# Modulation work of tile 1 in another order, and the pooling group of width 16 as pair sums on GpSimd and nine products on TensorE

### What does this kernel compute?

```python
mod = einsum('bd,de->be', silu(c), w_ada) + b_ada
sh1, sc1, ga1, sh2, sc2, ga2 = split(mod[:, None, :], 6, axis=-1)
h = _rms(x, g_pre1) * (1 + sc1) + sh1
u = einsum('btd,de->bte', h, w_in)              # xb | gb | pb
xc, new_conv = _causal_dwconv(xb, conv_buf, w_conv, b_conv)
hr, h_last = _rglru(xc, h0, w_a, b_a, w_i, b_i, lam)
lru_out = hr * gelu(gb)
# pooling: 4 groups of 128 channels, windows 2, 4, 8, 16
#   mean over the last w rows (fewer at the start of a prompt) minus the row itself
pz, new_pool = _multiscale_pool(pb, pool_buf, pos0)
pz = einsum('btgi,gij->btgj', pz.reshape(B, T, 4, 128), w_pool)
m = einsum('bte,ed->btd', concat([lru_out, pz * pool_scale]), w_out)
x = x + ga1 * _rms(m, g_post1)
h2 = _rms(x, g_pre2) * (1 + sc2) + sh2
... # the FFN with ga2
```

### What does the change do?

Modulation: part 3 is made after Q(1, 2) instead of after Q(1, 1), part 4 after W(0, 1) instead of after the first gates of tile 1, and G1 is spread after Q(1, 3) instead of after Q(1, 2). VectorE norms rows 0 and 1 of tile 2 one conv earlier, and evicts parts 3 and 4 later. The load of w_out is issued after the first cast of tile 1.

Pooling of width 16: GpSimd made four levels of sums, a scaling and a subtraction in f32, then TensorE one product. Now ScalarE evicts the group to bf16, GpSimd adds neighbouring rows once, and TensorE accumulates one product with the negated weights and eight with the weights over 16, at every second row. The first rows of the prompt get a small correction product, as the other groups had.

```diff
...
-        pzin = at("pzin", 116288, [128, TM], BF16)
...
+        ub = [at("ub0", 117312, [128, 1 + TM + 7], BF16), at("ub1", 118368, [128, 3 + TM + 5], BF16), at("ub2", 181920, [128, 7 + TM + 1], BF16), at("ub3", 179808, [128, 15 + TM + 1], BF16)]
+        wps = at("wps", 116288, [128, 4, 128], BF16)
+        wpn = at("wpn", 139648, [128, 4, 128], BF16)
...
+        up = at("up", 184256, [128, 15 + TM + 1], BF16)
-        extp = at("extp", 179808, [128, 528])
-        pAB = at("pAB", 184032, [128, 2, 528])
...
         def ada_bank(pi):
-            return {1: 4, 2: 6, 5: 4}.get(pi, 0)
+            return {1: 4, 2: 6, 4: 2, 5: 4}.get(pi, 0)
...
                 elif pi == 4:
-                    need(v_ada, 4)
+                    need(a_P, 8)
...
-                need(v_ada, {0: 1, 2: 5, 3: 5}[pi])
+                need(v_ada, {0: 1, 2: 4, 3: 4}[pi])
...
-                if g == 3:
-                    pe.matmul(ps[:, z_bank(k, g), 0:N], lhsT=wpool_sb[:, g, :], rhs=pzin[:, 0:N], start=True, stop=True).then_inc(p_Z, 1)
-                    return
                 TS = seqs(k)[2]
                 w = 2 ** (g + 1)
                 u3 = ub3(k, g)
+                if g == 3:
+                    need(g_pz, k + 1)
                 z3 = v3(ps[:, z_bank(k, g), 0:N], k)
                 pe.matmul(z3, lhsT=wpn[:, g, :], rhs=u3[:, :, w - 1:w - 1 + TS], start=True, stop=False)
-                for t in range(w if g else 1):
-                    ins = pe.matmul(z3, lhsT=wps[:, g, :], rhs=u3[:, :, t:t + TS], start=False, stop=(k > 0 and t == (w if g else 1) - 1))
+                taps = (0,) if g == 0 else range(0, 15, 2) if g == 3 else range(w)
+                src = up3(k) if g == 3 else u3
+                for t in taps:
+                    ins = pe.matmul(z3, lhsT=wps[:, g, :], rhs=src[:, :, t:t + TS], start=False, stop=(k > 0 and t == taps[-1]))
...
                 gates(k, 0)
                 if k == 0:
                     shift_in(1)
-                if k == 1:
-                    ada(4)
                 Q(k, 2)
                 if k == 1:
-                    bcast(2)
+                    ada(3)
                 gates(k, 1)
                 Q(k, 3)
+                if k == 1:
+                    bcast(2)
...
                     Q(1, 0)
                     ada(2)
                     Q(1, 1)
-                    ada(3)
                     continue
                 if k == 1:
                     bcast(3)
                 W(k - 1, 0)
                 W(k - 1, 1)
                 if k == 1:
+                    ada(4)
                     ada(5)
...
-                need(g_pz, k)
-                need(g_tp, tails(k - 1, 3))
...
-                    act.activation(out=extp[:, 15:15 + TM], in_=ps[:, 2 + g, :], func=AF.Identity, bias=bF[:, 8 + g, 0:1]).then_inc(a_P, 1)
...
-                if k == 1:
-                    spread(2, G1)
                 tanh(k, 1)
...
                 evG(k, 3)
+                if k == 1:
+                    spread(2, G1)
...
             for k in range(NT):
+                if k == 1:
+                    n1(2, 0)
                 conv_of(k, 1)
-                if k == 1:
-                    ev_ada(4)
                 resid(k - 2, 3)
-                if k >= 1:
+                if k >= 2:
                     n1(k + 1, 0)
+                if k == 1:
+                    n1(2, 1)
                 conv_of(k, 2)
+                if k == 1:
+                    ev_ada(3)
-                if k >= 1:
+                if k >= 2:
                     n1(k + 1, 1)
...
                     pool_lead(2)
+                    pool_lead(3)
...
                 scan(k, 0)
                 scan(k, 1)
                 if k == 1:
+                    ev_ada(4)
                     ev_ada(5)
...
                 mix(k, 3)
-                if k == 0:
-                    ev_ada(3)
...
-            def pool_adds(k, c):
...
-                for l in range(1, c + 2):
...
-                    n = ch.inc(g.tensor_tensor(out=n3[:, :, lo:W], in0=cur[:, :, lo:W], in1=cur[:, :, lo - sh:W - sh], op=ALU.add))
...
-                n = ch.inc(g.tensor_scalar(out=mean, in0=cur[:, :, 15:15 + TS], scalar1=1.0 / w, scalar2=None, op0=ALU.mult))
...
-                g.tensor_tensor(out=v3(pzin[:, 0:N], k), in0=mean, in1=e3[:, :, 15:15 + TS], op=ALU.subtract).then_inc(g_pz, 1)
+            def pairs(k):
+                W = 15 + seqs(k)[2]
+                g.wait_ge(a_P, 4 * k + 4)
+                g.wait_ge(g_hp, 4 * k + 4)
+                need(p_Z, 4 * k)
+                g.tensor_tensor(out=up3(k)[:, :, 0:W - 1], in0=ub3(k, 3)[:, :, 0:W - 1], in1=ub3(k, 3)[:, :, 1:W], op=ALU.add).then_inc(g_pz, 1)
...
-                tail_p(k, 3)
...
                 for q in range(4):
                     decay2(k, q)
-                pool_adds(k, 3)
-                if k == 0:
-                    g.wait_ge(p_ada, 3)
-                    g.dma_start(out=w_out_sb[:].rearrange("p k n -> p (k n)"), in_=w_out).then_inc(d_wout, 16)
+                pairs(k)
                 hstate(k, 0)
                 hstate(k, 1)
                 if k < NPT:
                     xcast(k + 1, 0)
                     tail_c(k + 1, 0)
                 if k == 0:
+                    g.wait_ge(p_ada, 3)
+                    g.dma_start(out=w_out_sb[:].rearrange("p k n -> p (k n)"), in_=w_out).then_inc(d_wout, 16)
                     ada(5)
...
```

More of the change, by code:

```diff
@@ L145, in build_nc @@
         mixT = at("mixT", 108096, [128, 8, TM], BF16)
-        pzin = at("pzin", 116288, [128, TM], BF16)
[L147 to L151, removed]
+        ub = [at("ub0", 117312, [128, 1 + TM + 7], BF16), at("ub1", 118368, [128, 3 + TM + 5], BF16), at("ub2", 181920, [128, 7 + TM + 1], BF16), at("ub3", 179808, [128, 15 + TM + 1], BF16)]
+        wps = at("wps", 116288, [128, 4, 128], BF16)
+        wpn = at("wpn", 139648, [128, 4, 128], BF16)
+        ramp = at("ramp", 182976, [128, 2, 16])
+        lead = at("lead", 183104, [128, 4, 16], BF16)
         gg = at("gg", 120384, [128, 4, TM])
@@ L259, in conv3 @@
             return v3(extc[:, q % 2, 0:Sq * (3 + TS)], k)
-        def pool3(k, g):
-            N, Sq, TS = seqs(k)
-            return v3(extp[:, 0:Sq * (15 + TS)], k)
         def ub3(k, g):
@@ L268, in ub3, with up3 @@
             return v3(ub[g][:, 0:Sq * (2 ** (g + 1) - 1 + TS)], k)
-        def tails(k, c):
-            return NPT + c + 1 if k == NPT else k + 1
+        def up3(k):
+            N, Sq, TS = seqs(k)
+            return v3(up[:, 0:Sq * (15 + TS)], k)
         def c4(ap2d):
@@ L490, in Q @@
                     need(a_P, 4 * (k - 1) + (2, 4)[q])
-                    if k == 2 and q == 1:
-                        need(v_ada, 6)
+                    if k == 2:
+                        need(v_ada, 5 + q)
                 else:
@@ L517, in Z @@
                 need(v_wp, 1)
-                if g == 3:
[L519 to L522, removed]
+                need(g_hp, 4 * k + g + 1)
+                need(a_P, 4 * k + g + 1)
                 if k == 0:
                     need(a_bc, 2)
-                    need(v_pz, min(g, 2) + 1)
+                    need(v_pz, g + 1)
                 if k < NPT:
@@ L760, in evP @@
                 need(v_init, 1)
[L761 to L776, removed]
@@ L777, in evP @@
-                need(g_pz, k)
-                need(g_tp, tails(k - 1, 3))
+                w = 2 ** (g + 1)
+                need(g_hp, 4 * k + g + 1)
+                need(p_Z, 4 * (k - 1) + g + 1)
                 if k < NPT:
                     need(v_bin, 3)
-                    act.activation(out=extp[:, 15:15 + TM], in_=ps[:, 2 + g, :], func=AF.Identity, bias=bF[:, 8 + g, 0:1]).then_inc(a_P, 1)
-                else:
-                    act.wait_ge(v_sb, 8 + g + 1)
-                    act.copy(out=pool3(k, g)[:, :, 15:15 + TS], in_=v3(ps[:, 2 + g, 0:N], k)).then_inc(a_P, 1)
+                    if k == NPT - 1:
+                        act.activation(out=stM[:, PP + g * 15:PP + g * 15 + 15], in_=ps[:, 2 + g, TM - 15:TM], func=AF.Identity, bias=bF[:, 8 + g, 0:1])
+                    act.activation(out=ub[g][:, w - 1:w - 1 + TM], in_=ps[:, 2 + g, :], func=AF.Identity, bias=bF[:, 8 + g, 0:1]).then_inc(a_P, 1)
+                    return
@@ L786, in evX @@
+                act.wait_ge(v_sb, 8 + g + 1)
+                need(g_tp, g + 1)
+                new = stM[:, SP_ + g * 240: SP_ + (g + 1) * 240].rearrange("p (s r) -> p s r", r=15)[:, :, 7:15]
+                act.copy(out=new, in_=v3(ps[:, 2 + g, 0:N], k))
+                act.copy(out=ub3(k, g)[:, :, w - 1:w - 1 + TS], in_=v3(ps[:, 2 + g, 0:N], k)).then_inc(a_P, 1)
             def evX(k, q):
@@ L1127, in pool_weights @@
                 v.wait_ge(d_wpool, 16)
-                for g in range(3):
+                for g in range(4):
                     v.tensor_scalar(out=wps[:, g, :], in0=wpool_sb[:, g, :], scalar1=1.0 / 2 ** (g + 1), scalar2=None, op0=ALU.mult)
```

(56 more changed lines are left out.)

### What did one profiled run look like?

The page is one execution under the profiler, slowest core; times in us unless marked ns, Lnnn a source line. Parts: engine busy times, 40 slices in busy tenths (PEclk is TensorE's granted clock), DMA queues, the critical chain, the costliest instruction groups (busy, mean ns, idle before and its releaser), DMA issues.

```text
span 851.7 us, 12973 instructions; the slowest of 8 cores (842.1 to 851.7 us)
## 1 busy us (share of the span) xinstructions
PE 736.0 (86%) x3800; PEld 345.5 (41%) x3800; DVE 531.4 (62%) x809; ACT 450.5 (53%) x860; POOL 257.4 (30%) x315
## 2 busy tenths in 40 slices
PE   0169689898969373999999999999999999999996
PEld 0034324233424231454454545445454444444442
DVE  0024594398896858398888888888888832322232
ACT  3025944778888374377666666665666621111211
POOL 2001262254836432044434434434434310000000
PEclk9978799899989698899999999999999999999999
DMA  9999959454928147733436422121210262233221
GB/s 195 172 168 210 211 108 175 54 177 107 264 104 199 61 118 183 146 81 52 79 70 125 91 44 40 25 51 25 42 35 2 50 210 99 100 130 117 99 99 74
DMA packets 58533, 93.52 MB, mean 110 GB/s; under 512 B 29632, under 2 KB 38220, under 8 KB 57440
## 3 DMA queue, kind: packets, MB, share of 16 engines
q0 software_dynamic: 10848, 35.52, 24.9%
q1 hardware_dynamic: 47064, 55.56, 22.1%
q10 hardware_dynamic: 552, 1.62, 0.6%
HBM read 101.87 MB, written 19.53 MB: 143 GB/s over the span
## 4 chain that ended last, share of the span: by engine, by line
PE 72%; DMA 7%; issue 6%; DVE 6%; ACT 6%; POOL 1%; another core or an unknown queue 1%; DVEq 0%; ACTq 0%; POOLq 0%; SPq 0%
PE ps L599 37%; PE ps L622 18%; DMA sb_stage<-w_ada 4%; PE ps L497 4%; PE ps L560 4%; PE ps L434 2%; DMA sb_xn<-xp 2%; PE ps L478 1%; DMA sb_wu<-w_up 1%; PE ps L613 1%; PE ps L432 1%; DVE sb_rt L1218 1%; PE ps L540 1%; DVE sb_mixT L1205 1%
## 5 line engine op out<-in xcount | busy, mean ns | idle before, releaser
L599 PE MATMUL ps<-sb_h2raw,sb_wu 128*128 128x512 bf16 (+1 forms) x1760 | 335.9, 353 | 2.0 <-ACT sb_h2raw L747 1.7
L599 PEld LDWEIGHTS ps<-sb_h2raw,sb_wu 128*128 128x128 bf16 x1760 | 166.2, 97 | 171.2 <-issue 6.0
L1514 POOL TENSOR_TENSOR sb_fT<-sb_acc 128x510 bf16<-128x510 f32 (+1 forms) x110 | 122.4, 1113 | 220.4 <-ACT sb_acc L896 169.8
L1263 DVE SCALAR_TENSOR_TENSOR sb_acc<-ps,sb_vecs,sb_acc 128x510 f32<-128x510 f32 (+1 forms) x220 | 142.6, 667 | 55.0 <-ACT sb_acc L892 55.0
L892 ACT ACTIVATE sb_acc<-ps,sb_beff,sb_vecs 128x510 f32<-128x510 f32 x176 | 133.7, 779 | 72.7 <-PE ps L599 72.2
L1267 DVE SCALAR_TENSOR_TENSOR sb_acc<-ps,sb_vecs,sb_acc 128x510 f32<-128x510 f32 (+1 forms) x220 | 136.4, 661 | 0.1
L622 PE MATMUL ps<-sb_wdA,sb_fT 128*128 128x512 bf16 x576 | 126.9, 379 | 0.0
L1279 DVE SCALAR_TENSOR_TENSOR sb_rt<-ps,sb_stats,sb_G 128x1024 f32<-128x1024 f32 x16 | 20.5, 1283 | 110.6 <-ACT sb_stats L702 110.6
L622 PEld LDWEIGHTS ps<-sb_wdA,sb_fT 128*128 128x128 bf16 x576 | 56.4, 98 | 68.0
L903 ACT ACTIVATE sb_rt<-ps 128x1024 f32<-128x1024 f32 x16 | 16.4, 1024 | 121.9 <-PE ps L622 121.9
L497 PE MATMUL ps<-sb_hT,sb_w_in_sb 128*128 128x512 bf16 (+1 forms) x320 | 72.3, 389 | 4.5 <-ACT sb_gg L813 2.4
(11 more groups left out here) (179 smaller groups left out, 782.2 us busy)
## 6 DMA issues: line engine op xcount, KB each, us to landing
sb_stage<-w_ada POOLq DMA_DIRECT2D x6, 2048.0 KB, 59.2
sb_wu<-w_up POOLq DMA_DIRECT2D x22, 512.0 KB, 5.3
sb_x1l<-x1scr SPq DMA_DIRECT2D x17, 512.0 KB, 4.0
yp<-sb_x1l SPq DMA_DIRECT2D x16, 512.0 KB, 2.9
sb_xn<-xp SPq DMA_DIRECT2D x11, 512.0 KB, 8.9
sb_wdA<-w_down POOLq DMA_DIRECT2D x3, 1536.0 KB, 14.0
sb_xr<-xp SPq DMA_DIRECT2D x8, 512.0 KB, 5.0
x1scr<-sb_xr SPq DMA_DIRECT2D x8, 512.0 KB, 6.9
```

Source lines behind the costliest of these rows:

```text
L599: ins = pe.matmul(ps[:, u_bank(n) + h, 0:N], lhsT=wu[:, j % 4, kk, h, :], rhs=h2T[:, kk, c0:c0 + N], start=(kk == 0), stop=(kk == 7))
L1263: c[h] = ch.inc(v.scalar_tensor_tensor(out=a, in0=u_ps(n, h, 1), scalar=v_ffn(h, j, 1), in1=a, op0=ALU.mult, op1=ALU.add))
L1514: g.tensor_tensor(out=fT[:, j, c0:c0 + N], in0=acc[:, n % 3, 0, 0:N], in1=acc[:, n % 3, 1, 0:N], op=ALU.mult).then_inc(g_f, 1)
```

### How fast was the old version?

| what | us |
|---|---|
| median of 3 runs | 852.8 |
| the profiled execution's own time | 853.22 |
| its span (slowest core, core 7) | 851.7 |
| spans of the 8 cores | 842.1 to 851.7 |
| PE busy | 736.0 (86%) |
| DVE busy | 531.4 (62%) |
| ACT busy | 450.5 (53%) |
| POOL busy | 257.4 (30%) |

### Did it help?

Change in run time: +0.37%.

The changed kernel took 856.37 us, the median of 17 runs, beside 852.69 us for the kernel before on the same chips. The ratio is 1.0037, with a 95% interval of 1.0026 to 1.0048: about 3.2 us slower, where 3.3 us of gain had been forecast, and 0.4 us above the top of the range. A median here is taken over all executions, a ratio only over those in which neither half of the chip had fallen to a lower clock, so the two can differ in the last digits.

What follows compares the result with a forecast made beforehand. TensorE and VectorE were taken to share the limit until the FFN at about 342 us. Tiles 1 to 4 summed as 2.5 + 2.0 + 0.8 - 2.0 = 3.3 us of gain: 849.5 us, range 843.5 to 856 us in 8 of 10 cases.

Steps and rivals of the forecast that it cites:

- The bound: Until the FFN at about 342 us, TensorE and VectorE share the limit tile by tile; mixer gains or losses reach the end.
- The wait for the weights of part 4: In tile 1, TensorE's 3.34 us wait for these weights goes, because part 4 is now made late.
- TensorE's wait for ScalarE, behind the x rows: In tile 1, this 3.12 us wait goes only in part, as the x loads stand behind the saving of part 3.
- tile 1 was to gain 2.5 us: Tile 1 as a whole: 2.5 us of gain, net of the added products.
- Part 4's 1.85 us: In tile 1, part 4's own 1.85 us moves into a stretch where TensorE is full.
- Two scans of VectorE: In VectorE's pooling work: two scans take 2.45 us alone instead of 3.79 us beside GpSimd's sums.
- Tile 2: Where VectorE sets the pace: about 2 us remain as gain, after TensorE becomes the limit.
- tile 3: VectorE's saving and the added TensorE products nearly cancel: 0.8 us gained.
- Tile 4: Little contention to win, and the added products, 3.11 us at a low clock, stand before W: 2 us lost.
- The strongest way to the other side: All tiles: TensorE is the limit everywhere, VectorE's saving is waited out, the added products cost their full price; about 858 us.

### Why was the prediction wrong?

The main cause of the slower time is the order of two things in SyncE's program. SyncE saves the row of modulation part 3 (the scale SC2) and only then loads two blocks of x rows for tile 2; ScalarE waits for those rows ahead of the evictions that TensorE's bcast of part 3 and output products need. In the kernel before the saving was done at 125.45 us and the loads left at 131.38 and about 137.8, when VectorE's norms had freed their buffers. The change moves those norms earlier and part 3 later, so now the saving, at 131.96, is what holds the loads: with the loads put ahead of it they left from 121.9 on. With the two loads issued ahead of the saving, and nothing else changed, the kernel went from 0.37% slower than before to 0.9993 of it (0.9974 to 1.0012), about 3.8 us. With the modulation order alone changed and the old pooling kept, the kernel was 4.8 us slower than before (ratio 1.0056, 1.0033 to 1.0079); with the loads first as well the ratio was 1.0009 (0.9986 to 1.0032). That the same swap would do nothing for the kernel before is read from its trace and was not run.

- The bound, TensorE and VectorE in turn until the FFN at 342 us, with everything behind it passed on: right. The mixer grew by 5.0 and 2.6 us in two profiled executions, in the mean of the cores, and the time by 3.2 us.
- The wait for the weights of part 4 goes: right. It was 4.59 us in the mean of the cores and is 0.
- TensorE's wait for ScalarE, behind the x rows, was to go in part, because the first of those loads "can't leave earlier than before", and tile 1 was to gain 2.5 us: this is the step that failed. The hold on the loads was seen, but priced as a smaller gain when it was a loss. Counted from the start of tile 1's transposes, in the mean of the cores: the first load left 36.7 us in, instead of 35.1; the second left earlier than before, but ScalarE had its rows at 53.9 us (53.4 when profiled again) instead of 53.3. TensorE meanwhile began the pooling inputs of tile 1 at 45.4 us (45.8) instead of 48.3. The arrival stayed where it was and the work ahead of it came sooner, so ScalarE's wait for the first rows grew from 1.48 to 4.84 us (3.89), TensorE's before the bcast from 1.10 to 2.61 (1.74), and the bcast began at 57.5 us (57.0) instead of 57.1. All that was gained ahead of it was gone. Behind it the bcast and the first two output products took 10.8 us (10.0) instead of 9.7, with the clock fallen on six cores (three) instead of three, and the rest of the stretch 22.9 us instead of 21.2, which is part 4 in its new place. The stretch lost 3.1 us (1.9). With the loads first the bcast began at 55.0 us and the first two output products took 6.92 us, against 8.36 in the changed kernel.
- The size of that wait was also read from one core: 3.12 us is the slowest core's, and in the mean of the cores only 1.10 us was there to be won.
- Not foreseen in tile 1: GpSimd issues part 5's load when part 3 is made, and its casts stand behind it. TensorE's waits for casts from 118 to 196 us rose from 3.04 to 5.56 us in the mean. Also 1.4 us of waiting for the spread of G1 came new.
- Part 4's 1.85 us moves into a stretch where TensorE is full: right, 1.77 us.
- Two scans of VectorE, which took 3.79 us beside GpSimd's sums, take 2.45 us without them: right, in tiles 2 and 3 on all eight cores. The Trainium skill, in "SBUF — State Buffer", "SBUF: two separate sides", says that a VectorE instruction with two SBUF inputs and a GpSimd one that reads SBUF share a port pair, and that whichever starts first has it for its whole length while the other waits. The trace agrees: a norm that started 0.10 us ahead of a square took 1.28 us and the square 2.08, and one that started 0.07 us behind a square took 2.06 us and the square 1.05. What followed from the scans was mis-sized: GpSimd's squares no longer waited for the widest group's eviction and got ahead of VectorE's norms, whose two groups in tile 2 went from 2.48 and 2.47 to 3.26 and 3.25 us. Tile 2 gained 0.9 to 1.0 us where 2.0 were booked, and tile 3 lost 0.1 to 0.6 us where a gain of 0.8 was booked.
- Tile 4 was to lose 2 us, as its added products would cost 3.11 us at a low clock: it lost 1.5 to 2.4 us, but the products took 1.89 us on all eight cores. The size came out without the price that stood behind it.
- The strongest way to the other side was the pooling on TensorE at its full price, 858 us. The time did end on that side, but not by that: with the pooling change alone the kernel was at 1.0014 (0.9993 to 1.0034). The price itself was real. Without seven of the eight products the stages behind tile 1 took 3.8 to 5.0 us less, but tile 1 took 2.2 to 3.3 us more, which fits that TensorE reached the held-up evictions sooner. It may also be why the parts don't add: 0.56% for the modulation order and 0.14% for the pooling alone, 0.37% together, as TensorE waits the less the later it comes to a fixed arrival. But the intervals are about 0.2% wide to each side for the parts, so that they don't add is not clear of noise.

On the changed kernel's slowest core TensorE waited 4.66 us, and the granted clock was 0.55, mostly the 1.2 GHz level, over the bcast and the first output products; with the loads first there was no wait and it was 1.00, the 2.4 GHz level, in the same place. The Trainium skill says in "TensorE: Matmul & The Clock Gate", "What's actually happening", that the throttled clock is the default and activity releases it. The trace agrees with that.

Still open: what the GpSimd order costs by itself (moving part 5's load behind the casts wasn't tried), and whether the change with both orders mended would be faster than before. With the x loads first alone, the changed kernel can't be told from the kernel before.

### What carries over to other kernels?

When a producer is moved later, list every queue that waits for it, and what stands behind that wait in the same queue. Here a 68 KB save held two loads that had nothing to do with it, and the same producer held GpSimd's casts. And before a gain is booked for a shorter chain, find the arrival that the chain meets next: if that is fixed, the time won becomes a wait, and on TensorE a wait can cost more than its length, as the clock may fall in it.

### What did the runs show of the hardware?

- Two 512 KB loads of x rows, on the slowest core of each kernel, took 15.3 us (before), 17.7 us (changed) and 12.0 us (loads first) in the median from issue to landing in the stretch 118 to 160 us, where 2 MB weight loads are under way.
- Two waits of TensorE of much the same length can cost differently: the first two output products took 6.9 to 7.0 us on cores where the clock held and 8.2 to 9.7 us where it fell. In one execution of the changed kernel a core that had waited 1.92 us took 6.91 us for them, and one that had waited 1.87 us took 9.61.
- When VectorE and GpSimd met on SBUF, the instruction that started second was the longer one, by 0.8 to 1.0 us with a norm of 1.28 and a square of 1.05 us. A VectorE instruction with one input in PSUM, a multiply by the gate in the residual, took 1.27 us beside GpSimd's sums and 1.27 us without them.
